# FoX layer on one core: q, k and v of heads 1 to 3 by seven half-sized products per unit, o of heads 0 to 2 through DRAM

### Which function is being tuned?

```python
h = _rmsnorm(x, norm_mix[i])
proj = h @ w_in                                   # 512 x 2048 by 2048 x (3 * 1024 + 4)
q = _heads(proj[..., :A]) * (HEAD_DIM ** -0.5)
k = _heads(proj[..., A:2 * A])
v = _heads(proj[..., 2 * A:3 * A])
cum = jnp.cumsum(jax.nn.log_sigmoid(proj[..., 3 * A:] + b_f), axis=1).transpose(0, 2, 1)
logits = q @ k^T + cum[t] - cum[s]                # s <= t
o = softmax(logits) @ v
x = x + _merge_heads(o) @ w_out
h = _rmsnorm(x, norm_ffn[i])
x = x + _swiglu(h, w_gate_up, w_down)
return _rmsnorm(x, final_norm)
```

### What was edited?

Head 0 is projected as before. For heads 1 to 3, each of q, k and v of a head is a unit (nine units): its 2048 x 256 weights are cut into four parts of 1024 x 128, hT into four quarters of 1024 rows by 256 tokens, and the unit is seven products of 8 x 3 = 24 matmuls of 256 tokens. Parts are added by VectorE (two per unit) and by DMA (two per unit); every one of the seven operands is split; results are copied, combined and scaled quarter by quarter. Four sums of hT's quarters (H1 to H4) are formed while head 0 is projected, by DMA additions and VectorE, and split like the rest. H1 and H2 lie where oT lies, so o of heads 0 to 2 is stored to DRAM and loaded back in the last unit. v is scaled by the token's root as it is taken from its transposes, not before. The loop over heads is unrolled.

```diff
-    FIRST_WO = PER_HEAD * H
+    FIRST_WO = PER_HEAD
+        H1, H2, H3, H4 = S1, S2, A21, halves(split_flat, 0)
+        HEAD_SEVEN = ((A11, 0), (H1, 1), (H2, 0), (A12, 3), (H3, 0), (H4, 2), (A22, 0))
+        HEAD_SLOTS = {"B11": (2, 0), "B12": (3, 1), "B22": (4, 4), "B21": (5, 5)}
+        def head_bank(at, which):
+            return ps[:, ((0, 1, 2, 3), (1, 0, 3, 2))[at.g % 2][which], 0:HALF]
...
 SyncE
-            with sp.Fori(1, H) as h:
-                load_head(h)
+            def load_after_head(g):
+                at = HeadUnit(g)
+                if g + 2 < HEAD_UNITS:
+                    sp.wait_ge(u_lo, at.part(4))
+                    load_head_part("B12", g + 2)
+                if g + 1 < HEAD_UNITS:
+                    sp.wait_ge(u_lo, at.part(5))
+                    load_head_part("B22", g + 1)
+                    sp.wait_ge(u_lo, at.part(6))
+                    load_head_part("B21", g + 1)
+                if g + 2 < HEAD_UNITS:
+                    load_head_part("B11", g + 2)
+            def store_o(h):
+                sp.wait_ge(o_ready, NH * (h + 1))
+                for part in range(2):
+                    sp.dma_start(o_heads[:, part, NH * h:NH * h + NH, :],
+                                 f32(o_kept[part]).rearrange("p (k t) -> p k t", t=BANK)).then_inc(o_stored, 16)
...
 GpSimd
+            def head_sums(at):
+                pool.wait_ge(u_sum, at.sums(2))
+                wait_head_loaded(pool, "B22", at.g)
+                sum_turn()
+                pool.dma_start(head_part(at, 4), slot(head_slot("B22", at.g)), accum_op=ALU.add).then_inc(u_added3, 16)
+                pool.wait_ge(u_lo, at.part(2))
+                wait_head_loaded(pool, "B21", at.g)
+                sum_turn()
+                pool.dma_start(head_part(at, 6), slot(head_slot("B21", at.g)), accum_op=ALU.add).then_inc(u_added4, 16)
+            def load_o(first, last, which):
+                pool.wait_ge(o_stored, 32 * (H - 1))
+                pool.wait_ge(u_product, HeadUnit(HEAD_UNITS - 1).product(1 + which))
+                sum_turn()
+                for part in range(2):
+                    pool.dma_start(oT[part][:, first:last, :], o_heads[:, part, first:last, :]).then_inc(o_back[which], 16)
...
 VectorE
+            def head_unit(at):
+                first, turns_p = at.g == 0, at.w == 0 and at.h > 1
+                if not first and not turns_p:
+                    take_quarter(at.prev(), 0, 6)
+                head_lo(at, 1)
+                second_head_sum(at)
+                if first:
+                    sum_low(H3, a21_sum[0], 0, 7)
+                head_lo(at, 2)
+                if first:
+                    sum_low(H3, a21_sum[1], 1, 8)
+                if at.g == 1:
+                    row_max(0)
+                if not first and not turns_p:
+                    split_qk(at.prev())
+                if at.w == 2:
+                    decay_of(at.h)
+                if turns_p:
+                    take_pT(at.h - 1)
+                head_lo(at, 3)
+                if at.g == 1:
+                    row_scale(0)
+                dve.wait_ge(u_product, at.product(2))
+                dve.wait_ge(u_copied, at.copied(2))
+                nc.vector.tensor_tensor(head_bank(at, 2), second_copy, head_bank(at, 0),
+                                        ALU.subtract).then_inc(u_combined, 1)
...
 TensorE
+            def head_product(at, e):
+                g, n = at.g, at.first + e
+                tokens, which = HEAD_SEVEN[e]
...
+                out = head_bank(at, which)
+                pe.wait_ge(u_hi, at.part(e))
+                for k in range(QK8):
+                    for part in range(2):
+                        ins = nc.tensor.matmul(out, head_ring(0, n)[:, k * P:(k + 1) * P],
+                                               tokens[part][:, k * HALF:(k + 1) * HALF],
+                                               start=e < 2 and k == 0 and part == 0, stop=False, skip_group_check=True)
+                ins.then_inc(u_highs, 1)
+                pe.wait_ge(u_lo, at.part(e))
+                for k in range(QK8):
+                    ins = nc.tensor.matmul(out, head_ring(1, n)[:, k * P:(k + 1) * P],
+                                           tokens[0][:, k * HALF:(k + 1) * HALF],
+                                           start=False, stop=k == QK8 - 1, skip_group_check=True)
+                ins.then_inc(u_product, 1)
+            def head_unit(at):
+                turns_p, before = at.w == 0 and at.h > 1, at.h - 1
+                head_product(at, 0)
+                if at.g == 1:
+                    scores(0)
+                if turns_p:
+                    turn_p(before)
+                head_product(at, 1)
+                if at.g == 0:
+                    turn_v(0, 0)
+                    turn_v(0, 1)
+                if turns_p:
+                    turn_v(before, 0)
+                head_product(at, 2)
+                if at.g == 1:
+                    turn_p(0)
+                if turns_p:
+                    turn_v(before, 1)
+                head_product(at, 3)
+                if at.w == 2:
+                    scores(at.h)
+                if turns_p or at.g == 1:
+                    weigh_v(before)
+                head_product(at, 4)
+                head_product(at, 5)
+                head_product(at, 6)
...
-            with pe.Fori(1, H) as h:
-                head(At(0, PER_HEAD, h), h, before=h - 1)
+            for g in range(HEAD_UNITS):
+                head_unit(HeadUnit(g))
...
 w_out
+            mix(0, 1, opening, first=True)
+            mix(0, 0, opening, first=True)
+            mix(0, 2, opening, first=True)
+            weigh_v(h)
+            mix(0, 3, opening, first=True).then_inc(slab_used, 1)
             pe.wait_ge(lo_ready, wo.count(2))
+            pe.wait_ge(o_back[1], 32)
+            for tb in range(NT):
+                mix(0, tb, middle)
```

More of the change, by code:

```diff
@@ L68 @@
 SEVENS = 14
+HEAD_UNITS = 9
 def counted(first, per, r, more):
@@ L116, in next, with __init__, part, product @@
         return Unit(self.r, self.u + 1)
+class HeadUnit:
+    def __init__(self, g):
+        self.g, self.h, self.w = g, 1 + g // 3, g % 3
+        self.first = 7 * g
+        self.end = g == HEAD_UNITS - 1
+    def part(self, e):
+        return self.first + e + 1
+    def product(self, e):
+        return self.first + e + 1
+    def sums(self, j):
+        return 2 * self.g + j
+    def combined(self, j):
+        return 2 * self.g + j
+    def copied(self, j):
+        return 2 * self.g + j
+    def taken(self, j):
+        return 3 * self.g + j
+    def added_by_dma(self):
+        return 16 * (self.g + 1)
+    def split_before(self):
+        return QK + 2 * (self.h - 1) + self.w
+    def scaled_before(self):
+        return 2 * (self.h - 1) + self.w
+    def next(self):
+        return HeadUnit(self.g + 1)
+    def prev(self):
+        return HeadUnit(self.g - 1)
 class Down:
@@ L239, in fox_layer @@
         operand_raw = [placed(f"operand{e}_raw", kb + 4, [P, PAIRS, HALF]) for e, kb in enumerate(OPERAND_AT)]
+        first_sum_at = placed("first_sum_at", 136, [P, SLAB])
+        second_sum_at = placed("second_sum_at", 144, [P, SLAB])
+        a21_sum = [placed(f"a21_sum{i}", 168 + 4 * i, [P, PART])[:] for i in range(2)]
+        a11_sum = [placed(f"a11_sum{i}", 176 + 5 * i, [P, PART])[:] for i in range(2)]
         hT_both = sb("hT", [P, 2, ND, S], F32R)
@@ L352, in slot, with head_ring, head_slot, head_part @@
             return flat(raw)[:, n * PART:(n + 1) * PART]
+        H1, H2, H3, H4 = S1, S2, A21, halves(split_flat, 0)
+        HEAD_SEVEN = ((A11, 0), (H1, 1), (H2, 0), (A12, 3), (H3, 0), (H4, 2), (A22, 0))
+        HEAD_SLOTS = {"B11": (2, 0), "B12": (3, 1), "B22": (4, 4), "B21": (5, 5)}
+        pieces = [slice(i * PART, (i + 1) * PART) for i in range(2)]
+        a12_sum = [flat(tmp)[:, c] for c in pieces]
+        second_copy = tmp[:, 3, HALF:S]
+        o_kept = [t[:, 0:NH * BANK] for t in pT]
+        def head_ring(part, n):
+            return split[part][:, 1, n % 2 * PART:(n % 2 + 1) * PART]
+        def head_slot(name, g):
+            return HEAD_SLOTS[name][g % 2]
+        def head_part(at, e):
+            return slot(head_slot(PART_OF[e], at.g))
+        def wait_head_loaded(eng, name, g):
+            n = head_slot(name, g)
+            eng.wait_ge(u_in[n], 16 * ((g // 2 if n < 4 else g) + 1))
+        def head_bank(at, which):
+            return ps[:, ((0, 1, 2, 3), (1, 0, 3, 2))[at.g % 2][which], 0:HALF]
+        def head_quarter(which):
+            d, second = {3: (0, 0), 2: (1, 0), 0: (0, 1), None: (1, 1)}[which]
+            return vT[:, d, second * HALF:(second + 1) * HALF]
+        def root_half(which):
+            second = which in (0, None)
+            return root_row[:, second * HALF:(second + 1) * HALF]
+        def v_bank(h, b):
+            return PVB[b] if h == H - 1 else SC[2 + b] if h == 0 else SC[3]
+        def pv_bank(h, d):
```

(255 more changed lines are left out.)

279 lines of the change are left out of this document (207 added, 72 removed).

### Where does the old version spend its time?

How to read it: one execution, slowest core, us unless ns; L and a number is a source line. 1 busy time by engine, 2 the same in 40 slices (tenths; PEclk the granted TensorE clock), 3 DMA queues, 4 the chain that set the end, 5 groups by cost and what they waited for, 6 DMA issues and landing times.

```text
span 1725.2 us, 24509 instructions
## 1 busy us (share of the span) xinstructions
PE 1710.5 (99%) x8861; PEld 1462.4 (85%) x8861; DVE 1214.5 (70%) x1323; ACT 780.4 (45%) x956; POOL 174.4 (10%) x276
## 2 busy tenths in 40 slices
PE   9999999999999999999999999999999999999997
PEld 7888888888888888888888888888887888888886
DVE  5543434336877777777777777777779978878886
ACT  6322322233445454555445454454455544444454
POOL 1000000001001111111111111111101000000043
PEclk9999999999999999999999999999999999999999
DMA  7332332252257777777777777777778877876854
GB/s 228 96 95 77 84 86 73 85 208 74 74 159 177 180 205 194 194 178 187 184 195 181 180 182 204 199 184 182 187 237 239 254 232 206 248 185 189 255 153 144
DMA packets 306436, 296.44 MB, mean 172 GB/s; under 512 B 9424, under 2 KB 258528, under 8 KB 300752
## 3 DMA queue, kind: packets, MB, share of 16 engines
q1 hardware_dynamic: 288704, 223.67, 42.3%
q0 software_dynamic: 15120, 65.54, 19.7%
q10 hardware_dynamic: 2560, 6.53, 1.1%
HBM read 202.68 MB, written 27.26 MB: 133 GB/s over the span
## 4 chain that ended last, share of the span: by engine, by line
PE 97%; DVE 2%; ACT 0%; issue 0%; POOL 0%; DVEq 0%; POOLq 0%; ACTq 0%
PE ps L2168 31%; PE ps L2219 24%; PE ps L1919 21%; PE ps L2174 16%; PE ps L2152 2%; PE ps L2157 1%; DVE tmp L1371 1%; PE ps L2134 1%; DVE hT L1360 0%; PE ps L1946 0%; PE ps L2138 0%; PE ps L2029 0%; PE ps L1991 0%; DVE hT L1352 0%; PE ps L2037 0%
## 5 line engine op out<-in xcount | busy, mean ns | idle before, releaser
L1098 ACT ACTIVATE split<-raw 128x1024 fp32r<-128x1024 f32 x295 | 312.0, 1058 | 342.5 <-DVE raw L1614 112.7
L1603 DVE TENSOR_TENSOR split<-raw,split 128x1024 fp32r<-128x1024 f32 x295 | 360.5, 1222 | 139.1 <-ACT split L1098 134.9
L2219 PE MATMUL ps<-split,operand_hi 128*128 128x512 f32 x1232 | 380.7, 390 | 1.0 <-DVE operand_lo L1758 0.8
L2219 PEld LDWEIGHTS ps<-split,operand_hi 128*128 128x128 f32 x1232 | 231.2, 188 | 51.0 <-DVE operand_lo L1758 1.2
L1919 PE MATMUL ps<-hT,split 128*128 128x512 f32 (+1 forms) x1200 | 265.8, 382 | 0.1
L1919 PEld LDWEIGHTS ps<-hT,split 128*128 128x128 f32 x1200 | 218.2, 188 | 43.1 <-DVE split L1467 0.4
L2168 PE MATMUL ps<-hT,split 128*128 128x512 f32 x984 | 246.4, 392 | 0.0
L2219 PE MATMUL ps<-split,operand_lo 128*128 128x512 f32 x616 | 239.7, 389 | 0.0
L1198 ACT ACTIVATE split<-down_slot 128x2048 fp32r<-128x2048 f32 (+1 forms) x84 | 148.6, 1774 | 180.1 <-PE ps L2219 88.2
L2168 PEld LDWEIGHTS ps<-hT,split 128*128 128x128 f32 x984 | 177.0, 189 | 31.7
L1744 DVE TENSOR_TENSOR split<-down_slot,split 128x2048 fp32r<-128x2048 f32 (+1 forms) x84 | 177.2, 2109 | 20.9 <-ACT split L1198 17.4
(11 more groups left out here) (184 smaller groups left out, 1925.5 us busy)
## 6 DMA issues: line engine op xcount, KB each, us to landing
raw<-in_ffn_w_gate_up_dram SPq DMA_DIRECT2D x172, 512.0 KB, 4.7
raw<-raw POOLq DMA_DIRECT2D x81, 512.0 KB, 4.5
down_slot<-in_ffn_w_down_dram SPq DMA_DIRECT2D x32, 1024.0 KB, 7.1
raw<-in_fox_w_in_dram SPq DMA_DIRECT2D x24, 1024.0 KB, 5.7
a_sums<-pack SPq DMA_DIRECT2D x22, 1024.0 KB, 6.4
down_slot<-down_slot POOLq DMA_DIRECT2D x16, 1024.0 KB, 7.8
operand_raw<-a_sums SPq DMA_DIRECT2D x28, 512.0 KB, 6.8
down_slot<-in_ffn_w_down_dram SPq DMA_DIRECT2D x16, 768.0 KB, 6.0
```

What stands on the lines that cost most here:

```text
L1098: nc.scalar.activation(ring(r, 0, n), source, ACT.Copy).then_inc(t_hi, 1)
L1603: nc.vector.tensor_tensor(ring(r, 1, n), source, f32(ring(r, 0, n)), ALU.subtract).then_inc(t_lo, 1)
L2219: ins = nc.tensor.matmul(banks[:, tile, :], operand[e][part][:, i, tile * P:(tile + 1) * P], down_ring(dn, part_of_t, e)[:, i * BANK:(i + ...
```

### How long did it take before?

| what | value |
|---|---|
| time, median of 3 runs | 1727.99 us (1726.66 to 1728.02) |
| time of the profiled execution | 1726.96 us |
| its span | 1725.2 us |
| TensorE busy (matmul) | 1710.5 us, 99% of the span |
| VectorE busy | 1214.5 us, 70% |
| ScalarE busy | 780.4 us, 45% |
| GpSimd busy | 174.4 us, 10% |
| chain that ended last | PE 97%, DVE 2% |

### Faster or slower?

The edit cost 0.75% of the run time.

The changed kernel took 1740.45 us (median, 1738.79 to 1741.41) against 1727.33 us before on the same chip: ratio 1.0075, 95% interval 1.0063 to 1.0088, so 13 us slower. The profiled execution has a span of 1738.0 us.

What follows compares the result with a forecast made beforehand. TensorE alone was taken to bound the heads' stretch, so time saved there counts in full. 1728.0 us less 15.9 for the products plus 3 for waits gave 1715 us, range 1711 to 1723.

Steps and rivals of the forecast that it cites:

- the sums beside head 0 fit in VectorE's idle time: Head 0's projection: the added sums of hT's quarters were taken to fit VectorE's idle time, with no time charged for them.
- waits 3 us in all: First unit (H3's low parts) and start of w_out (o and w_out loads together): 3 us allowed for waits.
- The gain of the products: Heads 1 to 3: a unit goes from 21.86 to 20.09 us as seven products; nine units give 15.9 us.
- VectorE's load in the units: Units of heads 1 to 3: VectorE needs 54.7 us in about 70 us, 78%, so the load fits on average.
- half a microsecond of waiting at each of 63 products: Units: strongest way to slower; each product waits for its split or bank, 31.5 us return, 1744 us; slower given 0.05.

### Why was the prediction wrong?

The prediction was 1715 us, faster by 13 us; the change made the kernel 13 us slower, 1740.45 us against 1727.33 us.

**The main cause.** VectorE works in order, and beside head 0 the change put sums of hT's quarters in front of the rescaling and splitting that TensorE waits for. The sums need DMA copies and then DMA additions, and these had not landed: VectorE stood for 13.92 us until 61.37 us and for 10.47 us until 105.91 us. TensorE stood behind it for 9.94 us in head 0 and 3.70 us at the first unit, and after each of these two gaps ran for a while at the lower of its clock's two levels. With the same work, the same DMAs and the same products, and only the sums and their splits placed later in VectorE's and ScalarE's order and H4's buffer chosen so that its DMAs start sooner (the repaired kernel), the kernel took 1718.66 us: 21.8 us came back, and the change was worth 0.49% instead of costing 0.75%. The Trainium skill, "DVE: scalar operands, raw-bit mode, write accounting and state across instructions", section 5 (Flops that outlive an instruction), says that VectorE's queue is one in-order queue; the trace agrees: the rescaling of a slab that ran at 48.58 us before the change ran at 63.65 us, right after the first sum.

**The step that failed: "the sums beside head 0 fit in VectorE's idle time".** The prediction put their cost at nothing. As busy time they do fit: with the sums in a better place TensorE had no gap at all there, and VectorE was busy for 33.77 of 48 us. But the step compared busy time with idle time and never asked when a sum's inputs land. From the first issue to VectorE's start the copy and the addition of H4, the fourth of these sums, took 16.2 us (89.74 to 105.91 us), since the addition is issued only when the copy has landed. The Trainium skill, "DMA: Bandwidth & Descriptors", section "Two DMAs through the same engine are not ordered", asks for that wait of the issuing engine between two dependent DMAs; the trace shows the copies issued at 89.74 and the additions at 95.44 us. The prediction gave waits 3 us in all and looked for them at H3's low parts in the first unit and at the start of w_out. Head 0 alone cost 14.5 us (62.2 against 47.7 us) and the start of the first unit 7.8 us (13.6 us from head 0's end to the first transposes of v, against 5.8 us with the repair).

**The clock.** The granted clock was 0.89 over 44 to 92 us and 0.80 over 107 to 124 us of the changed kernel, 1.00 in both places with the waits gone. Right behind the two gaps it was 0.61 (69.5 to 75 us) and 0.59 (110.3 to 116.5 us). The slab after the 9.94 us gap took 13.12 us instead of 11.1, and the eight low-part matmuls at 114.00 us took 2.08 us instead of 1.12, which is the level of 1.2 instead of 2.4 GHz. No term of the prediction held this; by these rows it was about 2 us in head 0 (13.12 against 11.1 us) and about 2.7 us at the first unit (its first three rows took 3.01, 2.08 and 2.93 us, and 2.08, 1.12 and 2.08 us in the repaired kernel).

**The gain of the products was right.** A product took 2.88 us where 2.87 was reckoned, so 63 of them take 181.4 us where 18 slabs of 10.93 us took 196.7: 15.3 us less, against 15.9 predicted. Of this 8.6 us were left in the repaired kernel: 4.6 us went to three waits inside units (1.8 us for the softmax of head 0, twice 1.4 us for v's low parts before a transpose), and about 2 us are in pieces that were not followed up.

**VectorE's load in the units was not the trouble either.** The prediction reckoned 78% and feared, as its way to a slower kernel, half a microsecond of waiting at each of 63 products. The trace has 68% (50.65 of 74 us) and, apart from the start of the first unit, 4.6 us of waits in nine units. The direction of that fear came true, at another place and by another mechanism.

**Rivals.** Too much work on VectorE: excluded, since the time came back with the work unchanged. DMA traffic slowing the slabs: excluded as a cost to TensorE, since in the repaired kernel it had no gap in head 0 with the DMA engines at a busy share of 0.93; how far the traffic lengthened the copies and additions themselves was not tested. That the two repairs would simply add up was wrong as well: placing the sums later gave 14.5 us alone and H4's sooner DMAs 7.0 us alone, but together they gave only 15.3 us, because VectorE then reached H4's sum 4.0 us before its addition, and only the sum's later place removed the rest.

### What carries over to other kernels?

Work moved into an engine's idle time must be checked for when its inputs arrive and for what stands behind it in that engine's order, not only for its length: a chain of DMA copy and DMA addition is a latency (here 16 us for 2 x 512 KB), and an in-order engine that meets it early passes the whole wait to whoever is queued behind. Place such work behind everything that the bounding engine needs next, and as late as its own reader allows. After removing one wait, look again at the next: it may have been hidden by the first.

### What did the runs show of the hardware that had not been expected?

The copy and the addition of H4's quarter (each 2 x 512 KB inside SBUF) took 16 us from the first issue to VectorE's start when issued at 74.7, 76.9 or 89.7 us, with the DMA engines' busy share over these stretches at 0.75, 0.74 and 0.77. In all three the copies had landed 4.5 us after their issue, while VectorE went on 10.5 us after the issue of the additions, which bring the same number of bytes. Two slabs of 1 MB loaded between 30 and 125 us took a median of 16.1 us to land in the kernel with only the order altered, where the nine slabs of that stretch took a median of 5.8 us before; TensorE's only wait for a slab's split there was 0.5 us.
